# Gated delta rule in a hybrid decoder layer: chunks whose even and odd heads lie in different partition halves

## The chip, the cores and the metric

The kernel runs as one program on the 8 cores of one Trainium2 chip; each core computes one 64-row chunk of the prompt (8 x 64 = 512 rows), one of eight samples of 8 rows, and whatever both need. The metric is the device time of the slowest core in microseconds, the median of several runs.

## The reference

One layer of a hybrid decoder: a combined projection of the input, a convolution branch, a branch with a gated delta rule, a merge, cross-attention over 256 memory tokens and a squared-ReLU MLP. The change touches the delta rule alone, 4 heads with 128-wide keys and values, in chunks of 64 tokens:

```python
qkv, qkv_new = causal_dwconv(qkv_hist, qkv, p['w_short'])      # width 4, then silu
sol = solve_triangular(M, concat([(bc * eG) * kc, bc * vc]))   # M: unit lower, 64 x 64 a chunk
Wc, Uv = sol[..., :DK], sol[..., DK:]                          # "w" and "u" of a chunk
...
def step(S, xs):                                               # one chunk after the other
    U = uv_ - einsum('bhck,bhkv->bhcv', w_, S)
    o = eg_ * einsum('bhck,bhkv->bhcv', q_, S) + einsum('bhij,bhjv->bhiv', aqk_, U)
    S = egc_ * S + einsum('bhck,bhcv->bhkv', kt_, U)
```

The prompt has 8 such chunks in sequence; the sample has one chunk of 8 tokens with its own state.

## The kernel before

**Layout.** Tokens lie on partitions, 128 a tile: tiles 0 to 3 hold the prompt's chunks in pairs (the even chunk in partitions 0 to 63, the odd one in 64 to 127), tile 4 (LAST) the sample's 8 tokens, for all four heads alike. The convolved keys kf and values vf have tokens along the free dimension, per head: 512 prompt columns, then 8 of the sample, then zeros.

**Stages and order.** PLAN, a list by hand, sets the order on every engine: each entry names a stage and the range of its steps, and each bare integer lets that many slices of the large projections (the fill) go between. Every engine walks PLAN through follow() and runs the stages it has a function for. PRODUCTS takes from it the order in which stages use the four PSUM banks 4 to 7 in rotation; a bank is freed for its next user by the semaphore that READERS names for its last one, or else by the stage's own "_taken".

**The stages that the change touches.**
- The head: bdT turns the gate rows beta and decay from columns to tokens by 5 products with the matrix fold (bd_turned on TensorE; the reads of it and the decays ld on VectorE). taps on VectorE does the width-4 convolution of a window (k0 to k3, v0 to v3): per tap one operation over 512 prompt columns (L1767) and one over the sample's 8 (L1768); silu on ScalarE follows.
- wt, the w products: per tile and half, four heads in 64 x 64 quarter tiles, two tiles a bank pair; w_t<-bank on ScalarE (L1603) copies two tiles at a time.
- uv, the u products: per tile, four heads, both halves, one bank for each half ("paired" banks), so 9 banks with the sample; nine copies on ScalarE (values_by_token<-bank, L1609) of 64 x 512.
- aqk, the product of queries and keys. qn before it normalises the queries: on ScalarE a square root (q_root), on VectorE its reciprocal and a product (qn_taken).
- The recurrence. Per chunk c: ws on TensorE (w times state: four heads, each 128 x 64 wide, into one half of a bank), new_u on VectorE (L2022, u = values minus that, 64 x 512), a slice of fill on TensorE, ku on TensorE (keys_to_end times u: four heads, each over all 128 rows, with the other half of u zero), new_state on VectorE (four operations, L2030) and, for four chunks, mem_lo (L2036). sws, so and sku are the same for the sample, o the outputs of the core's own chunk; after them cvn, cvs and cvz finish the convolution branch, on and onz normalise the delta rule's output (onz has the reciprocal of 128 x 288, L2041).

**Fill around the recurrence.** Rows of the gate projections: L740, then L748 with 64-row tiles and L754 with 32-row tiles; from chunk 4 on, slices of the memory's keys and values, L785 (mk, mv). A weight is split into fp32r high and low parts: ScalarE makes w_hi, and ring_lo is made by VectorE (L1738) or, for parts 8 to 12, by POOL (L630), which does so behind the depthwise convolution.

**Loads.** SP issues the loads into a ring of weight buffers. Buffers 4 to 7 come into the ring late and, by JOIN_WAITS, only when what lay there is done with: buffer 6 waits for ku of all chunks and sku, buffer 7 for u_new of all.

Of the kernel before, what the change touches and what calls it, by code (L numbers as in the profile page):

```python
# [50 lines left out]
QT = 3 * HEADS  # L51
BLK = 16
# [75 lines left out]
for _name in FF_ORDER[1:]:  # L128
    for _i in range(4):
# [44 lines left out]
PAIRED = ("d1", "y1", "d2", "y2", "wt", "uv")  # L174
# [15 lines left out]
def build(nc, A):  # L190
# [52 lines left out]
    raw = [at(f"raw{i}", "vb", [P, 526], 2.25 * i) for i in range(2)]  # L243
    rawq = at("rawq", "vb", [P, HEADS, 78], 4.5)
# [7 lines left out]
    ut = [at(f"u{i}", "states", [P, HEADS, P], 4 + 2 * i) for i in range(2)]  # L252
    us = at("u_sample", "states", [P, HEADS, P], 8)
# [120 lines left out]
    def bank_read(stage, i):  # L374
        return [(S(n), per * (i + 1)) for n, per in READERS.get(stage, ((stage + "_taken", 1),))]
# [16 lines left out]
    def half_rows(c):  # L392
        return slice(CHUNK * (c % 2), CHUNK * (c % 2) + CHUNK)

# [67 lines left out]
    N_CONSTS = 10  # L462

    JOIN_WAITS = {4: (("wt", TILES),), 5: (("vt", TILES),), 6: (("ku", CHUNKS), ("sku", 1)), 7: (("u_new", CHUNKS), ("su_new", 1))}
    UV_BANKS = 2 * LAST + 1
# [34 lines left out]
    def _(sp_q):  # L500
# [54 lines left out]
        def caches():  # L555

            sp_q.wait_ge(S("d2"), TILES - 1)
            load(ck[:], A["kT"], "cache_loaded")
            sp_q.wait_ge(S("uv"), UV_BANKS)
            sp_q.wait_ge(S("wt"), TILES)  # L560
            load(cv[:], A["v"], "cache_loaded")
# [8 lines left out]
        store("pdelta", sp[:], (S("state_new"), CHUNKS))  # L570
        store("sdelta_out", ss[:], (S("sstate_new"), 1))
# [12 lines left out]
    def _(pool):  # L584
# [7 lines left out]
        G.memset(kf[:, :, SEQ + DEC_SEQ:], 0.0).then_inc(S("consts"), 1)  # L592
        G.memset(vf[:, :, SEQ + DEC_SEQ:], 0.0).then_inc(S("consts"), 1)
        G.memset(sp[:], 0.0).then_inc(S("consts"), 1)
        G.memset(ut[0][:], 0.0).then_inc(S("consts"), 1)
        G.memset(ut[1][:], 0.0).then_inc(S("consts"), 1)
        G.memset(us[:], 0.0).then_inc(S("consts"), 1)
# [121 lines left out]
    def _(pe):  # L719
# [206 lines left out]
        def bd_turned(i):  # L926
# [3 lines left out]
            pe.wait_ge(S("const_loaded"), 48)  # L930
            for t in range(TILES):
                n = P if t < LAST else DEC_SEQ
                ins = product(out[0:n, 8 * t:8 * t + 8], bdr[:, t * P:t * P + n], fold)
# [33 lines left out]
        def grow(t):  # L967
# [3 lines left out]
            if t == TILES:  # L971

                for k, cols in enumerate((slice(CHUNK, P), slice(0, CHUNK))):
                    for h in range(HEADS):
                        o = (HEADS * k + h) * CHUNK
                        ins = product(out[:, o:o + CHUNK], ld[:, LAST - 1 + k, h:h + 1].broadcast_to([P, P]), triu[:, cols])
# [118 lines left out]
        def w_t(k):  # L1095

            if k % 2:
                return
            if k == LAST:
                out = free("wt", k)  # L1100
                inverse_ready(LAST)
                pe.wait_ge(S("kb_ready"), TILES)
                for h in range(HEADS):
                    ins = product(out[:, h * CHUNK:(h + 1) * CHUNK], kth[half_rows(0), LAST, h], yinv[half_rows(0), LAST, h])
                ins.then_inc(S("wt"), 1)
                return
            outs = free_two("wt", k)
# [11 lines left out]
        def uv(k):  # L1119

            if k % 2:
                return
            t = k // 2
            outs = (free("uv", k),) if t == LAST else free_two("uv", k)
            inverse_ready(t)
            pe.wait_ge(S("vt_taken"), t + 1)
            for h in range(HEADS):
                for c, out in enumerate(outs):
                    rows = half_rows(c)
                    ins = product(out[rows, h * P:(h + 1) * P], yinv[rows, t, h], vb[rows, t, h])  # L1130
            ins.then_inc(S("uv"), len(outs))

        def aqk_(i):
# [3 lines left out]
            for h in range(HEADS):  # L1137
                product(out[:, h * CHUNK:(h + 1) * CHUNK], kf[:, h, tile_cols(LAST - 1)], qf[:, h, 0:OWN])
# [5 lines left out]
        def from_state(out, t, c, state):  # L1144

            rows = half_rows(c)
            return each_head(out[rows], lambda o, h: product(o, wt[:, t, h, rows], state[:, h]))

        def outputs(out, n, state, u_, a, cols):

            for h in range(HEADS):
                o = out[:, h * n:(h + 1) * n]
                product(o, state[:, h], qe[:, h, cols], stop=False)
                ins = product(o, u_[:, h], aqk[:, a, h, 0:n], start=False)
            return ins

        def joins(out, t, u_):

            return each_head(out, lambda o, h: product(o, ktail[:, t, h], u_[:, h]))

        def sws(i):

            out = free("sws", 0)
            pe.wait_ge(S("wt_taken"), TILES)
            from_state(out, LAST, 0, ss).then_inc(S("sws"), 1)
# [9 lines left out]
        def sku(i):  # L1175

            out = free("sku", 0)
            pe.wait_ge(S("consts"), N_CONSTS + 4)
            pe.wait_ge(S("ktail_ready"), TILES)
            joins(out, LAST, us).then_inc(S("sku"), 1)  # L1180

        def ws(c):

            out = free("ws", c)
            pe.wait_ge(S("wt_taken"), 2 * (c // 4) + 2)
# [1094 lines left out]
```

## Time and profile before

| what | value |
|---|---|
| median of 3 runs | 396.57 us (395.92 to 397.12) |
| profiled execution: time / span of the slowest core | 396.79 / 395.0 us |
| spans of the eight cores | 391.9 to 395.0 us |
| busy on the slowest core: TensorE, weight loads, VectorE, ScalarE, POOL | 96%, 73%, 59%, 50%, 24% |
| chain that ended last: TensorE, VectorE, ScalarE, DMA | 72%, 11%, 6%, 3% |
| mean granted clock of TensorE on core 6 and on the others | 0.987; 0.993 to 0.997 |

The page stands for the slowest core. Times within the span are counted from its start on each core; the timelines below are those of core 0. "x8" is a count of records: an fp32 product leaves two. A bracket at a row's end gives the idle time before it on that engine and what ended it.

### The profile page before, as it was taken

What the parts mean: (1) busy time and instruction counts of PE and PEld (TensorE: products, weight loads), DVE (VectorE), ACT (ScalarE), POOL (GpSimd) and SP (SyncE); (2) the same over time, 40 slices, a digit from 0 to 9 for tenths busy, and PEclk for the clock granted to TensorE, in tenths of its full rate; (3) what the DMA queues carried; (4) which work ended last, traced back from release to release, by engine and by line L of the source; (5) the groups of instructions that cost most, each with busy time, mean ns of one, the idle gap of its engine ahead of it and who ended that gap; (6) DMA issues with size and microseconds to landing.
All of it is one profiled execution on the core that took longest, in us unless ns stands there. A gap on an engine that the chain in (4) does not pass through costs nothing.

```text
span 395.0 us, 7940 instructions; the slowest of 8 cores (391.9 to 395.0 us)
## 1 busy us (share of the span) xinstructions
PE 377.9 (96%) x3226; PEld 288.1 (73%) x3226; DVE 232.9 (59%) x426; ACT 197.1 (50%) x344; POOL 96.5 (24%) x119
## 2 busy tenths in 40 slices
PE   8899999999998799999999999999999999999992
PEld 3699999999936498579997365656873776677761
DVE  1668969746673503553354430555148899998954
ACT  2529488646873466003463230433137597776821
POOL 3000000019799999904200000070000000000000
PEclk9999999999999969999999999999999999999998
DMA  6983330785772354663199999993789999999961
GB/s 154 308 286 115 107 108 2 198 289 183 246 260 108 110 158 164 214 212 108 47 309 323 346 335 275 292 315 124 254 259 305 321 331 343 316 328 346 352 72 30
DMA packets 18084, 88.43 MB, mean 224 GB/s; under 512 B 4416, under 2 KB 6720, under 8 KB 8064
## 3 DMA queue, kind: packets, MB, share of 16 engines
q1 hardware_dynamic: 18048, 87.92, 69.4%
q8 instruction: 26, 0.43, 0.4%
q14 instruction: 10, 0.08, 0.1%
HBM read 86.67 MB, written 1.24 MB: 223 GB/s over the span
## 4 chain that ended last, share of the span: by engine, by line
PE 72%; DVE 11%; ACT 6%; issue 3%; DMA 3%; SPq 3%; DVEq 0%; ACTq 0%
PE bank L785 33%; PE bank L924 15%; PE bank L748 9%; PE bank L740 9%; PE bank L754 4%; DMA state_sample<-sdelta 3%; SPq L512 3%; DVE ring_lo L1738 3%; ACT keys_by_token L1517 1%; ACT ff_hi L1426 1%; ACT a_in L1558 1%; ACT h L1444 1%; DVE state L2030 1%; DVE values L1767 1%; PE bank L1310 1%
## 5 line engine op out<-in xcount | busy, mean ns | idle before, releaser
L1738 DVE TENSOR_TENSOR ring_lo<-ring,ff_hi 128x2048 fp32r<-128x2048 f32 x28 | 63.4, 2287 | 6.4 <-ACT ff_hi L1426 6.3
L1426 ACT ACTIVATE ff_hi<-ring 128x2048 fp32r<-128x2048 f32 x28 | 53.2, 1912 | 9.2 <-PE bank L785 8.1
L1426 ACT ACTIVATE w_hi<-ring 128x1024 fp32r<-128x1024 f32 x24 | 24.9, 1053 | 38.7 <-PE bank L785 25.1
L1738 DVE TENSOR_TENSOR ring_lo<-ring,w_hi 128x1024 fp32r<-128x1024 f32 x19 | 25.4, 1348 | 23.0 <-ACT w_hi L1426 22.8
L785 PE MATMUL bank<-x_hi,w_hi 128*128 128x260 f32 x128 | 37.1, 290 | 0.0
L785 PE MATMUL bank<-x_hi,ring_lo 128*128 128x260 f32 x128 | 36.2, 283 | 0.0
L785 PE MATMUL bank<-x_lo,w_hi 128*128 128x260 f32 x128 | 36.1, 282 | 0.0
L623 POOL TENSOR_TENSOR conv_out<-conv_out,conv_tap 128x408 f32<-128x408 f32 x30 | 31.7, 1058 | 2.4
L740 PE MATMUL bank<-x_own,ring 128*128 128x96 f32 (+1 forms) x256 | 30.4, 276 | 0.0
L740 PEld LDWEIGHTS bank<-x_own,ring 128*128 128x128 f32 x256 | 29.5, 192 | 0.2
L619 POOL TENSOR_TENSOR conv_tap<-u,par 128x408 f32<-128x408 f32 x30 | 27.1, 903 | 0.0
L785 PE MATMUL bank<-ff_hi,hidden_hi 128*96 128x512 f32 x64 | 25.5, 398 | 0.0
L785 PE MATMUL bank<-ff_hi,hidden_lo 128*96 128x512 f32 x64 | 25.2, 393 | 0.0
L785 PEld LDWEIGHTS bank<-x_hi,w_hi 128*128 128x128 f32 x128 | 24.1, 188 | 1.3 <-issue 0.8
L785 PE MATMUL bank<-ring_lo,hidden_hi 128*96 128x512 f32 x64 | 25.0, 391 | 0.0
L785 PEld LDWEIGHTS bank<-x_lo,w_hi 128*128 128x128 f32 x128 | 24.1, 188 | 0.0
L785 PEld LDWEIGHTS bank<-x_hi,ring_lo 128*128 128x128 f32 x128 | 24.1, 188 | 0.0
L604 POOL TENSOR_TENSOR a<-a_all,consts 128x256 f32<-128x256 f32 x4 | 2.9, 726 | 82.2 <-DVE a_all L1957 82.2
L2030 DVE SCALAR_TENSOR_TENSOR state<-state,small,bank 128x128 f32<-128x128 f32 x32 | 9.0, 342 | 19.4 <-PE bank L924 19.4
L785 PE MATMUL bank<-w_hi,mem_hi 128*128 128x256 f32 x64 | 18.8, 294 | 0.7 <-DVE ring_lo L1738 0.7
L785 PE MATMUL bank<-mem_hi,w_hi 128*128 128x256 f32 x64 | 19.1, 299 | 0.0
L785 PE MATMUL bank<-ff_hi,h_hi 128*96 128x512 f32 x48 | 19.1, 397 | 0.0
(339 smaller groups left out, 857.5 us busy)
## 6 DMA issues: line engine op xcount, KB each, us to landing
ring<-w SPq DMA_DIRECT2D x75, 1024.0 KB, 7.6
x<-xT SPq DMA_DIRECT2D x4, 544.0 KB, 10.3
ring<-w SPq DMA_DIRECT2D x2, 512.0 KB, 9.6
mem<-memT SPq DMA_DIRECT2D x1, 1024.0 KB, 11.9
cache_k<-kT SPq DMA_DIRECT2D x1, 1024.0 KB, 15.4
cache_v<-v SPq DMA_DIRECT2D x1, 1024.0 KB, 17.8
consts<-cst SPq DMA_DIRECT2D x1, 412.0 KB, 8.7
g<-g SPq DMA_DIRECT2D x1, 288.0 KB
```

The costliest lines, as they stand in the source:

```text
L512: sp_q.dma_start(dst, src).then_inc(S(sem), 16)
L619: G.tensor_tensor(conv_tap[k % 2][:], u[:, :, k:k + CONV_N], taps[:, :, k:k + 1].broadcast_to([P, CT, CONV_N]), mul)\
L623: G.tensor_tensor(cvo[:], cvo[:], conv_tap[k % 2][:], add).then_inc(S("conv_sum"), 1)
L740: ins = T.matmul(out[:, j * P:j * P + n], lhsT=w[:, kb], rhs=rhs(kb), start=(kb == 0), stop=(kb == KB - 1))
L748: T.matmul(out[0][CHUNK * b:CHUNK * (b + 1), 0:PC], lhsT=stationary(kb, 0, OWN), rhs=w[:, PC * b:PC * (b + 1)], start=start, stop=stop)
L754: ins = T.matmul(out[1][32 * b:32 * b + 32, 0:SC], lhsT=stationary(kb, OWN, PAD), rhs=w[:, SC * b:SC * (b + 1)], start=start, stop=stop)
L785: ins = T.matmul(out, lhsT=a, rhs=b, start=(start and i == 0), stop=(stop and i == 2))
L924: return T.matmul(out, lhsT=lhsT, rhs=rhs, start=start, stop=stop)
L1310: ins = T.transpose(out[:, j * P:j * P + PAD], hid_rows[:, a:a + P], ident[0:PAD, 0:PAD])
L1426: A_(high, w, ACT.Copy).then_inc(S("w_hi"), 1)
L1738: TT(low, w, high.bitcast(f32), sub).then_inc(low_made(n)[0], 1)
L2030: ins = STT(state[:, h], state[:, h], eglast[:, t, h, c % 2:c % 2 + 1], bank(stage, c)[:, h * P:(h + 1) * P], mul, add)
```

## The change

**Rows.** For odd heads (h = 1, 3) the prompt's last chunk, 7, is stored in front: chunk c of an odd head lies in half (c + 1) mod 2, in tile (c + 1) // 2 mod 4, while an even head keeps half c mod 2 and tile c // 2; the sample's tokens of an odd head start at partition 64 of tile 4. half_of, tile_of and place_of say so. A chunk's even and odd heads thus always lie in different halves. taps writes odd heads that way: 448 prompt columns in one operation, the last chunk and the sample's part (64 columns each) in the other; a memset and a longer raw1 go with that.

**Products.** ws writes even and odd heads into different halves of one bank and 256 columns of it, alternating between the halves. ku and sku are 8 products in the four quarters of the array (64 rows of keys and u, 64 state rows out), with two banks, one for even and one for odd heads; u is 128 x 256, and no half of it has to be zero. uv puts both chunks of a tile in one bank: five banks rather than nine, in the order UV_ORDER (sample, tile 3, 0, 1, 2), copied by ScalarE as 128 x 256 and four times 128 x 512. The sample's wt uses two banks.

**Around it.** bdT has 11 products with half of fold each. READERS frees qn's bank at q_root. In PLAN a skip entry between wt and uv goes, and 6 slices instead of 4 stand before cvz and onz.

```diff
-        ("wt", 0, 5), ("skip", 2, 3), ("uv", 0, 9), ("aqk", 0, 1), ("sws", 0, 1), ("ws", 0, 1), 1, ("so", 0, 1), ("ku", 0, 1), ("sku", 0, 1), 1]
+        ("wt", 0, 6), ("uv", 0, 5), ("aqk", 0, 1), ("sws", 0, 1), ("ws", 0, 1), 1, ("so", 0, 1), ("ku", 0, 2), ("sku", 0, 2), 1]
...
-    PLAN += [("ku", _c, _c + 1), 1]
-PLAN += [("on", 0, 1), 1, ("cvn", 0, 1), 1, ("cvs", 0, 1), 4, ("cvz", 0, 1), ("onz", 0, 1)]
+    PLAN += [("ku", 2 * _c, 2 * _c + 2), 1]
+PLAN += [("on", 0, 1), 1, ("cvn", 0, 1), 1, ("cvs", 0, 1), 6, ("cvz", 0, 1), ("onz", 0, 1)]
...
-           "sku": (("sstate_new", 1),), "kt": (("kth", 1),), "sc": (("att_exp", 1),)}
+           "sku": (("sstate_new", 1),), "qn": (("q_root", 1),), "kt": (("kth", 1),), "sc": (("att_exp", 1),)}
...
+        def half_of(c, h):
+            return (c + h) % 2
+        def tile_of(c, h):
+            return c // 2 if h % 2 == 0 or c == CHUNKS else (c + 1) // 2 % LAST
...
+            def turn(t, rows, side, a):
+                o = 8 * t + 4 * side
+                return product(out[rows, o:o + 4], bdr[:, a:a + rows.stop - rows.start], (fold_even, fold_odd)[side])
...
+            out = free("uv", k)
+            p = UV_ORDER[k]
...
+            for c in ((CHUNKS,) if p == LAST else (2 * p, 2 * p + 1)):
+                for h in range(HEADS):
+                    t, rows = place_of(c, h)
+                    o = (2 * (c % 2) + h // 2) * P
+                    ins = product(out[rows, o:o + P], yinv[rows, t, h], vb[rows, t, h])
...
-            return each_head(out[rows], lambda o, h: product(o, wt[:, t, h, rows], state[:, h]))
+            for h in range(HEADS):
+                t, rows = place_of(c, h)
+                pair = h // 2
+                ins = product(out[rows, pair * P:(pair + 1) * P], wt[:, t, h, slice(0, CHUNK) if t == LAST else rows], state[:, h])
...
-            return each_head(out, lambda o, h: product(o, ktail[:, t, h], u_[:, h]))
+            for pair in range(HEADS // 2):
+                for half in range(2):
+                    for side in range(2):
+                        h, dims = 2 * pair + side, half_rows(half)
+                        t, rows = place_of(c, h)
+                        ins = product(outs[side][dims, pair * P:(pair + 1) * P], ktail[rows, t, h, dims], u_[rows, pair])
```

The instructions of TensorE from the last w tile (keys_by_token times inverse_t) to the query-key product, before and after:

```order
L924 MATMUL bank<-inverse_t,keys_by_token 128x64 [waits kb_ready,y_first_act,wt_taken]
L924 MATMUL bank<-inverse_t,keys_by_token 128x64 x3
L924 MATMUL bank<-values_by_token,inverse_t 64x128 [waits y2_taken,vt_taken,wt_taken]
L924 MATMUL bank<-values_by_token,inverse_t 64x128 x7
...
L924 MATMUL bank<-values_by_token,inverse_t 64x128 [waits vt_taken,y_first_act,uv_taken]
L924 MATMUL bank<-values_by_token,inverse_t 64x128 x3
L924 MATMUL bank<-queries,keys 128x64 [waits qn_taken,uv_taken]
```

```order
L946 MATMUL bank<-inverse_t,keys_by_token 64x64 [waits y_first_act,kb_ready,wt_taken]
L946 MATMUL bank<-inverse_t,keys_by_token 64x64 x7
L946 MATMUL bank<-values_by_token,inverse_t 64x128 [waits y2_taken,y_first_act,vt_taken,wt_taken]
L946 MATMUL bank<-values_by_token,inverse_t 64x128 x3
...
L946 MATMUL bank<-values_by_token,inverse_t 64x128 [waits uv_taken]
L946 MATMUL bank<-values_by_token,inverse_t 64x128 x7
L946 MATMUL bank<-queries,keys 128x64 [waits qn_taken,uv_taken]
```

The sample's four u products move from the end to the front, and only the last tile's eight wait for a copy of ScalarE (uv_taken) instead of five tiles' worth.

TensorE around the state update of chunk 1 (u_106 times keys_to_end), before and after; ring_50 and ring_54 are weight buffers of the fill, x_own the core's rows:

```order
L924 MATMUL bank<-u_106,keys_to_end 128x128 [waits u_new,so_taken]
L924 MATMUL bank<-u_106,keys_to_end 128x128 x3
L754 MATMUL bank<-ring_50,x_own 32x256 x8
L924 MATMUL bank<-state,w_t 64x128 [waits state_new,wt_taken]
L924 MATMUL bank<-state,w_t 64x128 x3
L748 MATMUL bank<-ring_54,x_own 64x512 [waits w_loaded5]
L748 MATMUL bank<-ring_54,x_own 64x512 x3
```

```order
L946 MATMUL bank<-u_106,keys_to_end 64x128 [waits u_new,sstate_new,state_new]
L946 MATMUL bank<-u_106,keys_to_end 64x128 x7
L776 MATMUL bank<-ring_50,x_own 32x256 x8
L946 MATMUL bank<-state,w_t 64x128 [waits state_new,sstate_new]
L946 MATMUL bank<-state,w_t 64x128 x3
L770 MATMUL bank<-ring_54,x_own 64x512 [waits w_loaded5]
L770 MATMUL bank<-ring_54,x_own 64x512 x3
```

The order of stages and slices is the same; the state update is eight quarter products instead of four full ones, and it and the next w product wait for states where they waited for other readers of their banks.

## Rows read from the trace of the kernel before

**Rows 1.** Spans and mean granted clocks by core.

```profile
core 0: 392.7 us, clock 0.996
...
core 6: 395.0 us, clock 0.987
```

**Rows 2.** The page, chain of waits by engine.

```profile
PE 72%; DVE 11%; ACT 6%; issue 3%; DMA 3%; SPq 3%; DVEq 0%; ACTq 0%
```

**Rows 3.** Stretches, core 6: length, TensorE's busy time (records), granted clock, DMA share, GB/s.

```profile
135.00:140.00 5.00, 3.33 (x136) 0.91 0.01 3
140.00:145.00 5.00, 5.00 (x48) 0.50 0.49 151
```

**Rows 4.** The same stretches on core 0.

```profile
135.00:140.00 5.00, 3.10 (x118) 1.00 0.00 0
140.00:145.00 5.00, 4.39 (x70) 1.00 0.69 169
```

**Rows 5.** Timeline, core 0, TensorE, recurrence: start, duration, operation, shape, records.

```profile
173.53 1.06 PE L924 MATMUL bank<-u,keys_to_end 128*128 128x128 f32 x8
...
175.94 1.09 PE L924 MATMUL bank<-state,w_t 128*64 128x128 f32 x8
...
178.50 1.06 PE L924 MATMUL bank<-u,keys_to_end 128*128 128x128 f32 x8
```

**Rows 6.** Timeline, core 0, TensorE, a product in two column halves.

```profile
87.42 1.62 PE L924 MATMUL bank<-keys 128*64 128x64 f32 x48
```

**Rows 7.** Timeline, core 0, TensorE, w and u products.

```profile
134.42 1.16 PE L924 MATMUL bank<-inverse_t,keys_by_token 64*64 64x64 f32 x64
...
137.26 2.19 PE L924 MATMUL bank<-inverse_t,keys_by_token 64*64 64x64 f32 x72 [1.68 <-DVE queries L1992]
...
139.68 1.96 PE L924 MATMUL bank<-values_by_token,inverse_t 64*64 64x128 f32 x32 [0.22 <-ACT w_t L1603]
...
145.20 1.95 PE L924 MATMUL bank<-queries,keys 128*128 128x64 f32 x16
```

**Rows 8.** Timeline, core 0, ScalarE, copies of w and u.

```profile
135.71 1.02 ACT L1603 ACTIVATE w_t<-bank 128x1024 f32<-128x1024 f32 x1 [1.68 <-PE bank L924]
...
140.80 5.52 ACT L1609 ACTIVATE values_by_token<-bank 64x512 f32<-64x512 f32 x9 [0.93 <-PE bank L924]
```

**Rows 9.** Timeline, core 0, TensorE and VectorE, two early steps of the recurrence.

```profile
158.19 1.16 PE L924 MATMUL bank<-u,keys_to_end 128*128 128x128 f32 x8
...
159.28 1.07 PE L754 MATMUL bank<-ring,x_own 128*32 128x256 f32 x16
159.39 1.13 DVE L2030 SCALAR_TENSOR_TENSOR state<-state,small,bank 128x128 f32<-128x128 f32 x4 [2.12 <-PE bank L924]
...
160.66 0.95 PE L924 MATMUL bank<-state,w_t 128*64 128x128 f32 x7 [0.31 <-DVE state L2030]
...
163.37 1.16 PE L924 MATMUL bank<-u,keys_to_end 128*128 128x128 f32 x8
```

**Rows 10.** Timeline, core 0, POOL's low weights and the first memory slice.

```profile
163.54 5.12 POOL L630 TENSOR_TENSOR ring_lo<-ring,w_hi 128x1024 fp32r<-128x1024 f32 x2
...
171.99 0.39 PE L785 MATMUL bank<-mem_hi,w_hi 128*128 128x256 f32 x1
```

**Rows 11.** Timeline, core 0, the head: decay turn, last value taps, keys by token.

```profile
25.84 1.08 PE L924 MATMUL bank<-consts,bdr 128*128 128x8 f32 x10
...
62.13 0.75 DVE L1767 SCALAR_TENSOR_TENSOR values<-raw,par,values 128x512 f32<-128x512 f32 x1
...
64.16 1.09 PE L965 MATMUL bank<-consts,keys_by_token 128*128 128x128 f32 x8 [0.47 <-DVE keys_by_token L1935]
```

**Rows 12.** Timeline, core 0, behind the recurrence.

```profile
205.08 1.95 DVE L2041 RECIPROCAL rms_root<-rms_root 128x288 f32<-128x288 f32 x1
...
209.26 0.39 PE L785 MATMUL bank<-w_hi,mem_hi 128*128 128x256 f32 x1 [0.69 <-DVE ring_lo L1738]
```

More of the change, by code:

```diff
@@ L51 @@
 QT = 3 * HEADS
+RAW = 2 * QH + SEQ + DEC_SEQ
 BLK = 16
@@ L930, in bd_turned @@
             pe.wait_ge(S("const_loaded"), 48)
+            fold_even, fold_odd = (fold.rearrange("p (i s) -> p s i", s=2)[:, s] for s in range(2))
+            def turn(t, rows, side, a):
+                o = 8 * t + 4 * side
+                return product(out[rows, o:o + 4], bdr[:, a:a + rows.stop - rows.start], (fold_even, fold_odd)[side])
             for t in range(TILES):
-                n = P if t < LAST else DEC_SEQ
-                ins = product(out[0:n, 8 * t:8 * t + 8], bdr[:, t * P:t * P + n], fold)
+                turn(t, slice(0, P if t < LAST else DEC_SEQ), 0, t * P)
+                if 0 < t < LAST:
+                    turn(t, slice(0, P), 1, t * P - CHUNK)
+            turn(0, half_rows(0), 1, SEQ - CHUNK)
+            turn(0, half_rows(1), 1, 0)
+            ins = turn(LAST, slice(CHUNK, CHUNK + DEC_SEQ), 1, SEQ)
             ins.then_inc(S("bdT"), 1)
@@ L971, in grow @@
             if t == TILES:
-                for k, cols in enumerate((slice(CHUNK, P), slice(0, CHUNK))):
+                for k in range(2):
                     for h in range(HEADS):
                         o = (HEADS * k + h) * CHUNK
-                        ins = product(out[:, o:o + CHUNK], ld[:, LAST - 1 + k, h:h + 1].broadcast_to([P, P]), triu[:, cols])
+                        at_tile, cols = place_of(CHUNKS - 1 + k, h)
+                        ins = product(out[:, o:o + CHUNK], ld[:, at_tile, h:h + 1].broadcast_to([P, P]), triu[:, cols])
                 ins.then_inc(S("grow"), 1)
@@ L1119, in uv @@
         def uv(k):
[L1121 to L1131, printed above, removed]
+            out = free("uv", k)
+            p = UV_ORDER[k]
+            if k == 0:
+                for t in range(TILES):
+                    inverse_ready(t)
+                pe.wait_ge(S("vt_taken"), TILES)
+            for c in ((CHUNKS,) if p == LAST else (2 * p, 2 * p + 1)):
[3 more added lines that the diff above has]
+                    ins = product(out[rows, o:o + P], yinv[rows, t, h], vb[rows, t, h])
+            ins.then_inc(S("uv"), 1)
         def aqk_(i):
@@ L1898, in bd_turned @@
             src = bank("bdT", 0)
-            V.tensor_copy(bd[:, 0:LAST], heads(src[:, 0:8 * LAST], 8))
-            own(V.tensor_copy(bd[0:DEC_SEQ, LAST], src[0:DEC_SEQ, 8 * LAST:8 * TILES]))
+            for s in range(2):
+                of_side = bd.rearrange("p t (i s) -> p t s i", s=2)[:, :, s]
+                own.step(V.tensor_copy(of_side[:, 0:LAST], heads(src[:, 0:8 * LAST], 8)[:, :, 4 * s:4 * s + 4]))
+                rows = slice(CHUNK * s, CHUNK * s + DEC_SEQ)
+                own.step(V.tensor_copy(of_side[rows, LAST], src[rows, 8 * LAST + 4 * s:8 * LAST + 4 * s + 4]))
+            own.wait()
             own(TT(sp0, bd[:, :, 4:8], over(par[:, PAR["dt_bias"]:PAR["dt_bias"] + 4], TILES), add))
@@ L1916, in softplus @@
             own(TT(ld[:, 0:LAST], sp0[:, 0:LAST], over(nega, LAST), mul))
-            TT(ld[0:DEC_SEQ, LAST], sp0[0:DEC_SEQ, LAST], nega[0:DEC_SEQ], mul).then_inc(S("gate_dve"), 1)
+            by_side = [a.rearrange("p (i s) -> p s i", s=2) for a in (ld[:, LAST], sp0[:, LAST], nega)]
+            for s in range(2):
+                rows = slice(CHUNK * s, CHUNK * s + DEC_SEQ)
+                ins = TT(*(a[rows, s] for a in by_side), mul)
+            ins.then_inc(S("gate_dve"), 1)
         def gg(i):
```

177 lines of the change are left out of this document (108 added, 69 removed).

## The prediction, made before the changed kernel was run

> **What bounds the kernel now.** I read the view of the cores first: core 6 is the slowest, 395.0 us at a mean clock of 0.987, while core 0 ends at 392.7 us at 0.996 [rows 1]. The page then says that TensorE carries 72% of the chain of waits [rows 2]. So work taken off TensorE shortens the kernel wherever nothing else ends later; the question is where something does. The stretches show why core 6 is late: from 140 to 145 us its granted clock is 0.50, the 1.2 GHz level, with TensorE busy all the time [rows 3], while core 0 does the same work at 1.00 [rows 4]. Before it fell, the engine had been idle for much of the preceding stage on both cores. I therefore work the sum out on core 0, at the full clock, and come back to core 6 at the end.
>
> The change lies in three places: the w and u products (134 to 145 us on core 0), the eight steps of the recurrence (148 to 191 us), and the head of the program, where the shifted layout is made.
>
> **How fast tiles run.** A product of fp32 leaves two records. In the recurrence as it stands a state update (ku, 4 products, 8 records) and the twelve records behind it take 175.94 - 173.53 = 2.41 us, a w product (ws, 8 records) and twelve records 178.50 - 175.94 = 2.56 us [rows 5]; the twelve take about 1.43, so ku costs 0.98 and ws 1.13, near 0.115 per record of 128 columns with the whole array or one column half. Two column halves in turn: 48 records of 64 columns in 1.62 us with their tail, some 32 ns each, so about 60 for 128 columns [rows 6]. Four quarter tiles in turn, each row half with a bank of its own: 64 records of 64 columns in 1.16 us, 16 to 18 ns each, so about 33 for 128 columns [rows 7]. The new ws uses the second pattern: 8 x 0.06 = 0.48. The new ku has 16 smaller records in the third: 16 x 0.033 = 0.53. Each saves 0.45 at least, 0.55 where the switch between shapes is counted in.
>
> **Part 1, w and u products: -1.8 us.** Today the third pair of w tiles waits 1.68 us for the queries' reciprocal, because the bank is freed by qn_taken [rows 7]. Now q_root, the square root ahead of that reciprocal, frees it. So w runs from 134.42 to about 136.5; the fifth pair waits for the first copy on ScalarE (135.71 + 1.02, [rows 8]) and ends at 137.25; the second copy ends at 137.75 and the u products start at 137.9. They are 72 records as before. Two diagonal tiles in turn take 1.96 us for 32 today, with a tail of about 0.2 behind the last, so 55 ns each: 4.0 us, end 141.8. The nine copies on ScalarE (5.52 us, 0.61 each [rows 8]) become four of the same width and a shorter one, but the first bank to be reused is that of the last tile copied: the copies of the third and fourth tile start when the last product is out, 142.1, and end at 143.3. The query-key product behind starts at 143.4 instead of 145.20 [rows 7]. TensorE idles 1.5 us there, a new wait that replaces two smaller ones.
>
> Both row halves now write one bank at once, in different partitions; today they write two banks, and no row of before shows the new case. Bounds: nothing, or no overlap at all, 72 x 0.055 = +4.0 us. I take nothing, as the rows nearest to it [rows 7] run at the tiles' pace whatever the bank.
>
> The Trainium skill speaks against this: TensorEngine Tiling (Array Packing), Restrictions and Gotchas, says that different row tiles cannot access the same PSUM bank at the same time and that software has to see to it. By that rule the overlap of the u products would be lost; it is the first rival below.
>
> **Part 2, the first products: -1.8 us.** sws, ws, ku and sku of the first step follow each other on TensorE with slices between them and no wait: 4 x 0.45.
>
> **Part 3, steps 1 to 3: -2.9 us.** Here VectorE sets the end. From one ws to the next is 5.2 us: ws and the slice behind it (160.66 to 163.37), ku (1.09 to the next slice at 159.28), VectorE's four state operations 0.11 later (159.39, 1.13), 0.14 to the next ws, for which TensorE waits 0.31 [rows 9]. Afterwards it is ws 0.5, slice 1.8, ku 0.45, tail and semaphore 0.25, state 1.13, 0.14: 4.25, so 0.95 less in each of three steps. The slice under the state operations (16 records, 1.0 us) no longer covers them, TensorE idles 0.5 in each step: the saved ku shows in full, but nothing beyond it. VectorE's u operation changes from 64 x 512 to 128 x 256 elements and is shorter; the slice of 1.8 us hid it before and does so now.
>
> **Part 4, the first memory slice: -0.45 and +1.25 us.** ws of step 4 saves its 0.45; by then TensorE is 7.0 us ahead, and the slice behind it, at 171.99 before, could start at 165.0. Its low weights are made on POOL behind the convolution, which doesn't move: two of them from 163.54 in 5.12 us, the first ready at 166.1 [rows 10]. It starts at 166.25.
>
> **Part 5, steps 4 to 7: -3.4 us.** From ws to ws is 4.97 us with no wait (2.41 + 2.56, [rows 5]). The new sum on TensorE is 0.5 + 1.43 + 0.5 + 1.43 = 3.86; by VectorE it is ws 0.5, slice 1.43, ku 0.45, 0.25, 1.13, 0.14 = 3.9. The two are level, 1.0 less a step: 0.5 to the ws of step 5, 1.0 for each of two steps, 0.9 for the rest with the last ku.
>
> The loads behind go with it: by JOIN_WAITS, the SP queue holds the load into buffer 6, and all behind that, for the last ku, so they start as much earlier as that ends.
>
> **Part 6, behind the recurrence: -0.7 us.** The normalised output (onz) and the convolution's silu (cvz) move two slices later. Today the reciprocal of 1.95 us and its two followers stand on VectorE ahead of a ring_lo, for which TensorE waits 0.69 [rows 12]. Behind that ring_lo, they have two memory slices of 2.9 us before branch_conv needs them.
>
> **Part 7, the head: +1.35 us.** The decay turn has 11 products instead of 5. Ten records take 1.08 us [rows 11], so the three further full ones, six records, cost 0.65 and two halves and a small one about 0.3: +0.95, on a TensorE that does not idle there. Bounds: 0.3 if the small ones overlap, 1.3 if each costs a full one. The odd heads' taps on VectorE: per pair 512 + 8 elements become 448 + 128, which at 0.75 for 512 is 0.05 to 0.08 more in each of four pairs; with a memset and its wait, some 0.1 to 0.2, about +0.4 a head. Only v1 is in the way, ahead of the keys for which TensorE already waits 0.47 [rows 11]; the others stand before idle VectorE time.
>
> **Sum.** -1.8 - 1.8 - 2.9 - 0.45 + 1.25 - 3.4 - 0.7 + 1.35 = -8.45 us. The profiled execution took 396.79 us, 1.79 around its span; the median of the runs is 396.57. If a core loses its clock in the u products again, as core 6 did, that core keeps its lateness: 396.57 - 8.45 = 388.1 us. If none does, the next cores, at 393.2 us and below, set the end: about 386.3.
>
> **Rivals.**
> 1. The u products of two row halves in one bank don't overlap. For it: no row shows such a pair. Against: the partitions differ. Price: +4.0 on part 1, 392.1 us. The rule of the Trainium skill's TensorEngine Tiling (Array Packing), Restrictions and Gotchas, speaks for it.
> 2. The new ku doesn't get its four tiles and runs in two (16 x 0.06 = 0.96, as now): the change does half of what it says. Against it are the quarter tiles of [rows 7]. Nine times 0.45 is lost, 392.2 us.
> 3. Others end last in the steps: VectorE's subtraction for the memory stands between the state and u and slows down while POOL works, and POOL's low weights may be later than 166.1. Half a microsecond for each of four steps, 390.1 us.
> 4. Slower: the clock falls and stays low. Where: from the w products to step 3, where TensorE gets new idle time (1.5 us ahead of the query-key product, 0.5 a step). At 1.2 GHz work bound by TensorE takes twice as long, so from 17 us of such work on the whole gain is gone, and with 20 us the time is 398. For it: core 6 [rows 3]. Against: the other idle stretches shrink, core 0 kept its clock with 3.10 us busy of 5 [rows 4], and so it did in the steps that waited 0.31.
>
> **How the numbers follow.** Forecast, with or without a core at the lower clock: 0.67. Rival 1: 0.08, rival 2: 0.08, rival 3: 0.11, rival 4: 0.04; 0.02 for something else that is slower. The range goes from 385.0 (no core falls, and the head costs its lower bound) to 392.3, which takes in rivals 1 to 3. A measurement of this kernel can tell about 0.3%, 1.2 us, from no change. The forecast and rivals 1 to 3 are all below 395.4: faster 0.92. Slower is rival 4, less the part of it that ends level, and the unknown: 0.05. Within 0.3%: 0.03.
>
> **What the profile will show.** Part 1: a w stage without the wait of 1.68, u records at 55 ns and a wait ahead of the query-key product for ScalarE; at 110 ns rival 1 holds. Parts 2 to 5: ku as 16 records within 0.6 us, ws to ws at 4.25 and then 3.9, and a wait for POOL at the first memory slice. Part 6: no idle TensorE before the last memory product's ring_lo. Part 7: 22 records in the decay turn, and 0.9 us of waiting ahead of the last keys. Wrong would be a ku at 1 us, or a gap that grows by more than 0.5 us behind it.

## The result: faster by 0.9% where 2.1% was forecast

The changed kernel takes 393.04 us (median of 6 runs, 392.06 to 394.02) against 396.48 of the kernel before, a ratio of 0.991 (95% interval 0.989 to 0.993). The forecast was 388.1 us, the range 385.0 to 392.3. The profiled execution took 393.1 us, 1.9 around its span. Three executions of the versions below fell into a slower state, in which the cores of one die show a lower granted clock (432.2 us in e12_ku4, 430.0 and 441.2 in e14_gap), and no median here holds them.

The view of the cores, after, answers [rows 1]:

```profile
core 0: 389.0 us, clock 0.986
core 1: 388.2 us, clock 0.989
core 2: 391.2 us, clock 0.982
...
core 6: 385.3 us, clock 0.993
...
die 0 (median of its cores): 389.1 us, clock 0.986
die 1 (median of its cores): 386.3 us, clock 0.993
```

Before, one core of eight was late; now it is half of them, and they are later. Over 29 runs of the kernel before, on three chips, and the 6 of the changed one, cores with a mean granted clock of 0.993 or more end at 392.5 us before and 386.0 after (medians): 6.5 us gained at the full clock. The slowest core of a run ends at 394.7 before and 391.1 after, 2.2 and 5.1 us behind those. So 2.9 of the 6.5 us go back to the clock. 53 of 232 cores were below a mean of 0.99 before (23%), 24 of 48 after (50%). Nine later runs of the kernel before move its two medians to 392.7 and 394.5 us, which would make it 3.3 of 6.7.

The page's busy time and chain, after (before: 377.9 us, and [rows 2]):

```profile
PE 372.3 (95%) x3318; PEld 279.4 (71%) x3318; DVE 232.2 (59%) x433; ACT 194.8 (50%) x340; POOL 95.7 (24%) x119
...
PE 77%; DVE 9%; ACT 6%; issue 3%; DMA 3%; SPq 0%; DVEq 0%; ACTq 0%
```

**Where the time went at the full clock.** Core 6 kept its clock in the stretches that the change touches. Its timeline of TensorE, after:

```profile
24.80 2.09 PE L946 MATMUL bank<-consts,bdr 128*128 128x4 f32 x22
...
134.78 1.84 PE L946 MATMUL bank<-inverse_t,keys_by_token 64*64 64x64 f32 x106
137.19 0.81 PE L946 MATMUL bank<-inverse_t,keys_by_token 64*64 64x64 f32 x38 [0.56 <-issue]
138.95 4.15 PE L946 MATMUL bank<-values_by_token,inverse_t 64*64 64x128 f32 x72 [0.96 <-ACT w_t L1653]
144.29 1.95 PE L946 MATMUL bank<-queries,keys 128*128 128x64 f32 x16 [1.19 <-ACT values_by_token L1665]
...
168.96 0.67 PE L946 MATMUL bank<-u,keys_to_end 64*64 64x128 f32 x16
...
184.00 0.67 PE L946 MATMUL bank<-u,keys_to_end 64*64 64x128 f32 x16
```

Against core 0 before, each stretch from the start of one row to the start of the next:

| stretch | before | after | difference | forecast |
|---|---|---|---|---|
| decay turn to w products | 108.58 | 109.98 | +1.40 | +1.35 |
| w products to query-key product | 10.78 | 9.51 | -1.27 | -1.8 |
| query-key product to fifth ku (chunk 4) | 28.33 | 24.67 | -3.66 | -3.9 |
| fifth ku to last ku | 16.65 | 15.04 | -1.61 | -3.4 |
| last ku to the end | 202.5 | 201.3 | -1.2 | -0.7 |

The ends of the last two stretches before are a last ku at 190.18 and the span of 392.7. The sum is -6.3 us, from one core of each kernel; the two spans differ by 7.4, as the decay turn, the first row, comes 1.0 us earlier on this core. The forecast of the third line is its parts 2 to 4, -1.8 - 2.9 - 0.45 + 1.25; of the fourth, part 5 with the last ku's own share, which is in the fifth line here.

**Where the clock fell.** The stretches of cores 2 and 0, after; columns as in [rows 3]:

```profile
core 2: us, PE busy (x), PEclk, DMA share, GB/s
25.00:30.00 5.00, 5.00 (x44) 0.90 0.74 265
145.00:150.00 5.00, 3.81 (x40) 0.85 1.00 313
150.00:155.00 5.00, 5.00 (x23) 0.50 0.56 229
...
core 0: us, PE busy (x), PEclk, DMA share, GB/s
...
145.00:150.00 5.00, 5.00 (x31) 0.66 0.48 192
170.00:175.00 5.00, 5.00 (x42) 0.69 0.22 90
```

There are three places after: behind the decay turn at 25 to 35 us, behind the u products at 145 to 155, and behind the first memory slice at 165 to 175. Before, only the second was seen, and earlier ([rows 3]: 140 to 145).

### The profile page after: what moved, and what is told of

Same layout as the page of the kernel before. It is cut to its first block, busy times and chain, and to the rows that moved or that the text cites. A ratio compares the mean times of both kernels' runs of the same rounds, so it can differ in the third digit from the quotient of the medians.

```text
span 391.2 us, 8124 instructions; the slowest of 8 cores (385.3 to 391.2 us)
## 1 busy us (share of the span) xinstructions
PE 372.3 (95%) x3318; PEld 279.4 (71%) x3318; DVE 232.2 (59%) x433; ACT 194.8 (50%) x340; POOL 95.7 (24%) x119
## 4 chain that ended last, share of the span: by engine, by line
PE 77%; DVE 9%; ACT 6%; issue 3%; DMA 3%; SPq 0%; DVEq 0%; ACTq 0%
PE bank L807 38%; PE bank L946 13%; PE bank L770 10%; PE bank L762 9%; PE bank L776 4%; DMA x<-xT 3%; DVE ring_lo L1794 2%; ACT keys_by_token L1566 1%; ACT ff_hi L1475 1%; ACT a_in L1607 1%; PE bank L835 1%; ACT h L1493 1%; DVE state L2117 1%; PE bank L1359 1%; DVE values L1840 1%
## 5 line engine op out<-in xcount | busy, mean ns | idle before, releaser
L807 PEld LDWEIGHTS bank<-x_hi,ring_lo 128*128 128x128 f32 x128 | 24.9, 194 | 0.0
L807 PEld LDWEIGHTS bank<-x_lo,w_hi 128*128 128x128 f32 x128 | 24.9, 194 | 0.0
L807 PE MATMUL bank<-ff_hi,h_lo 128*96 128x512 f32 x48 | 18.9, 393 | 0.0
```

Of the source, the lines that this page charges most:

```text
L807: ins = T.matmul(out, lhsT=a, rhs=b, start=(start and i == 0), stop=(stop and i == 2))
```

## The experiments

The theory was that each place has its own cause in the change: the head its 22 narrow records, the second the new wait ahead of the query-key product, the third the wait ahead of the first memory slice. The rival was that the clock falls by chance. Ratios are to the kernel before on the same chip. The runs lie on several chips, whose medians of the kernel before differ by up to 0.9 us, so across rows the ratios compare better than the medians. "Falls" counts the cores of eight, in the profile of each run, with a granted clock of 0.95 or less in some stretch of 5 us there.

| run | median us | ratio (95%) | falls 20-40 | 130-160 | 160-180 |
|---|---|---|---|---|---|
| before | 396.5 | | 0 | 2 | 0 |
| after | 393.0 | 0.991 (0.989-0.993) | 2 | 3 | 2 |
| e1_cover | 392.6 | 0.991 (0.989-0.992) | 3 | 5 | 1 |
| e2_memlo | 390.5 | 0.986 (0.985-0.987) | 3 | 2 | 0 |
| e3_both | 391.0 | 0.987 (0.985-0.989) | 2 | 5 | 0 |
| e4_idle | 394.4 | 0.996 (0.994-0.997) | 3 | 8 | 0 |
| e5_aqk | 391.9 | 0.989 (0.987-0.991) | 4 | 3 | 0 |
| e6_bd | 390.6 | 0.985 (0.983-0.987) | 0 | 4 | 0 |
| e7_best | 390.5 | 0.984 (0.983-0.986) | 0 | 7 | 0 |
| e9_bdmem | 389.1 | 0.981 (0.980-0.983) | 0 | 5 | 0 |
| e10_fill | 390.1 | 0.984 (0.981-0.986) | 0 | 3 | 0 |
| e13_qn | 389.7 | 0.982 (0.978-0.986) | 0 | 5 | 0 |
| e14_gap | 389.8 | 0.983 (0.979-0.986) | 0 | 4 | 0 |
| e8_uvord, one run | 393.1 | | 2 | 4 | 3 |
| e11_wsord, one run | 393.9 | | 4 | 7 | 4 |
| e12_ku4, one run | 393.1 | | 4 | 5 | 2 |

Cores 2 and 5 of e14_gap also fell at 10 to 20 us, ahead of all that was changed, and no other core of any profile did; that profiled execution took 392.6 us.

### The wait ahead of the query-key product

**e1_cover** moves one slice of fill:

```diff
-("skip", 1, 2), 1, ("wt", 0, 6), ("uv", 0, 5), ("aqk", 0, 1)
+("skip", 1, 2), ("wt", 0, 6), ("uv", 0, 5), 1, ("aqk", 0, 1)
```

> One slice of fill (16 records, 1.07 us) is moved from ahead of the w products to behind the u products, where TensorE stood 1.19 us before the query-key product. Theory A (the new idle time ahead of the query-key product is what lets the clock fall there): no core or one falls below 0.9 between 143 and 155 us, cores at the full clock end at 384.5 to 385.5 us instead of 385.3 to 386.7, and the median is about 390. Theory B (the clock falls by chance, or for work done earlier): the full-clock cores gain the same 1.0 us, but two to four of eight cores still fall between 143 and 155 us, and the median is 392 or more.

The new wait was covered and nothing gained: 392.6 us, five falls. Timeline of TensorE, core 5 of e1_cover:

```profile
135.53 2.07 PE L946 MATMUL bank<-inverse_t,keys_by_token 64*64 64x64 f32 x122
139.42 0.70 PE L946 MATMUL bank<-inverse_t,keys_by_token 64*64 64x64 f32 x22 [1.81 <-issue]
140.95 5.72 PE L946 MATMUL bank<-values_by_token,inverse_t 64*64 64x128 f32 x72 [0.83 <-ACT w_t L1653]
146.60 1.07 PE L776 MATMUL bank<-ring,x_own 128*32 128x256 f32 x16
```

On cores at the full clock the w products began up to 1.0 us earlier (134.06 us on core 0, 135.04 in after); this core had fallen at the head. It stood 1.81 us in their middle, for nothing that the profile shows (0.56 on core 6 of after); the fall came one stage earlier, in the u products (5.72 us instead of 4.15). What they stand for shows in after itself. Timeline of core 4, and its DMA queue for instructions from 136.5 to 136.75 us (packets, MB, share of the engines):

```profile
136.04 1.84 PE L946 MATMUL bank<-inverse_t,keys_by_token 64*64 64x64 f32 x106
138.84 0.80 PE L946 MATMUL bank<-inverse_t,keys_by_token 64*64 64x64 f32 x38 [0.95 <-issue]
```

```profile
q8 instruction: 1, 0.02, 23.4%
```

A packet of 0.02 MB of instructions passes here. On cores 4, 5 and 6 of after such a packet came at about 136.6, 135.8 and 134.6, and work went on behind the same record (106) at 138.84, 138.14 and 137.19, each time 2.2 to 2.6 us later. On the other five cores it came 0.5 to 1.0 us ahead of the first w product, and there was no such gap. I read this as a wait for code; no run took the packet itself away. The other versions bear it out. The gap moves with the number of records ahead of it: behind record 106 in after, 122 where one slice of 16 records has moved behind (e1_cover, e3_both), 118 where the decay turn has 12 records fewer (e6_bd, e7_best, e9_bdmem, e10_fill, e14_gap). And in e9_bdmem it ends 2.2 to 2.8 us behind a packet on all eight cores. Before, the 1.68 us of waiting for the queries came behind record 64, and no such gap shows.

**e4_idle** lengthens the wait instead:

```diff
             out = free("aqk", 0)
+            pe.wait_ge(S("mem_hi"), 1)
             pe.wait_ge(S("qn_taken"), 1)
```

> The opposite dose: the query-key product also waits for the high part of the memory on ScalarE (mem_hi), so TensorE stands there for about 3.1 us instead of 1.19. Theory A: six or more of eight cores fall to the lower clock at 145 to 155 us, and the median rises by more than the 1.9 us of waiting, to 397 or more. Theory B: the same number of cores falls as in the changed kernel (two to four of eight) and the median rises by 1.9 us to about 395.

All eight cores fell, as theory A has it, but the median rose by 1.4 us (1.7 by the ratios), not 4, nearer to theory B's 1.9: the first memory slice, later now, no longer waited (on core 0 the step to the fifth ku took 4.2 us, where after had 4.9 and more), so the third place was spared. Core 5 of e4_idle, timeline and stretch:

```profile
146.74 3.55 PE L946 MATMUL bank<-queries,keys 128*128 128x64 f32 x16 [3.03 <-issue]
```

```profile
145.00:150.00 5.00, 3.26 (x16) 0.67 1.01 306
```

**e5_aqk** puts the query-key product ahead of the u products:

```diff
-("uv", 0, 5), ("aqk", 0, 1), ("sws", 0, 1)
+("aqk", 0, 1), ("uv", 0, 5), ("skip", 2, 3), ("sws", 0, 1)
```

> The query-key product goes ahead of the u products (with one skipped bank behind them), so it no longer waits for ScalarE's last copy. Theory A (idle TensorE ahead of that product makes the clock fall): the wait of 1.19 us is gone and no new one of its length takes its place, the full-clock cores gain 1.0 to 1.5 us, at most one of eight cores falls between 140 and 155 us, median about 390. Theory B (the falls do not depend on that wait): two to four of eight cores fall between 140 and 155 us all the same and the median is about 392.

The wait of 1.19 us is gone, the median 1.1 us lower, but three cores fell, now in the query-key and u products, as theory B has it. So behind a wait of 3.03 us ahead of that product every core fell (e4_idle), but the wait of 1.19 is not needed for a fall. The gap in the w products does not decide it either: over the eight versions that keep the wait of 1.19 and the early freeing of the bank, 24 of 51 cores with the gap fell at 130 to 160 us, and 10 of 13 without it; in after itself the three that fell are without. And 9 of these 34 had fallen in the u products, ahead of the wait (u in 5.8 to 6.2 us).

### The first memory slice

**e2_memlo** takes mem_lo out of the steps:

```diff
             TT(dst[:], values_of(c), heads(bank(stage, i)[:, 0:2 * P]), sub).then_inc(S(sem), 1)
+            if stage == "ws" and c == 0:
+                for part in range(MEM_PARTS - 1):
+                    mem_low(part)
...
-            if stage == "ku" and c < MEM_PARTS:
+            if stage == "ku" and c == 0:
+                mem_low(MEM_PARTS - 1)
```

mem_low(part) is the subtraction as it stood, of one quarter.

> VectorE's four subtractions for the memory (mem_lo) go from behind the state updates 0 to 3 to behind the first u (three of them) and behind the first state update (one). Theory A: the wait of 0.6 to 1.9 us ahead of the first memory slice goes, the step from the fourth to the fifth state update falls from 4.9 to 5.6 us to about 4.4, the falls of the clock at 165 to 175 us go (two of eight cores had one), those at 145 us stay; median 391.5 to 392.5. Theory B (POOL's low weights, ready near 166 us, set that slice, not mem_lo): the wait stays at 0.5 us or more and the median stays within 0.5 of 393.0.

Core 0 of after, timeline of VectorE, POOL and TensorE:

```profile
162.51 0.94 DVE L2123 TENSOR_TENSOR mem_lo<-mem,mem_hi 128x512 fp32r<-128x512 f32 x1
...
164.33 4.66 POOL L652 TENSOR_TENSOR ring_lo<-ring,w_hi 128x1024 fp32r<-128x1024 f32 x2
...
166.82 2.71 DVE L2123 TENSOR_TENSOR mem_lo<-mem,mem_hi 128x512 fp32r<-128x512 f32 x1
...
169.64 0.50 PE L807 MATMUL bank<-mem_hi,w_hi 128*128 128x256 f32 x1 [1.93 <-issue]
```

The fourth mem_lo takes 2.71 us instead of 0.94 while POOL makes its low weights, and TensorE starts the slice 0.1 us behind its end. The Trainium skill, SBUF — State Buffer, Who interferes with whom, says that a VectorE instruction with two SBUF inputs contends with a GpSimd instruction that reads SBUF; these rows agree. With mem_lo early (core 4 of e2_memlo: three parts in 3.42 us, hidden, and one) the step from the fourth to the fifth ku is 4.2 to 4.7 us on seven cores, 5.5 on the core that comes first and waits 1.2 us for POOL there, instead of 4.9 to 7.4:

```profile
148.60 3.42 DVE L2113 TENSOR_TENSOR mem_lo<-mem,mem_hi 128x512 fp32r<-128x512 f32 x3
153.51 0.81 DVE L2113 TENSOR_TENSOR mem_lo<-mem,mem_hi 128x512 fp32r<-128x512 f32 x1
```

No core fell at 160 to 180 us, here or in any version with mem_lo early (0 of 56 cores; 12 of 64 in the others of the new layout). The wait alone does not settle it: in e5_aqk, with mem_lo where it was, cores 0 and 5 waited 1.9 us there, like cores 0 and 3 of after, and no core fell; nor did any in e6_bd, with waits up to 1.1. The median is 2.5 us lower (2.1 by the ratios), more than theory A gave. **e3_both** adds e1's edit and is no better, 391.0 us, and five cores fall at 130 to 160, as theory B has it:

> Both edits together: the slice moved behind the u products, and mem_lo early. Theory A: nearly no core falls between 140 and 180 us, what is left is the head; full-clock cores end at 383.5 to 384.5 us and the median is 387 to 389. Theory B: cores fall all the same, median 391 or more.

### The head

**e6_bd** has the decay turn in 5 products, and VectorE moves the odd heads' columns:

```diff
             for t in range(TILES):
+                n = P if t < LAST else DEC_SEQ
+                ins = product(out[0:n, 8 * t:8 * t + 8], bdr[:, t * P:t * P + n], fold)
...
+            own.step(V.tensor_copy(odd[hi, 0:LAST], from_odd[lo, 0:LAST]))
+            own.step(V.tensor_copy(odd[lo, 1:LAST], from_odd[hi, 0:LAST - 1]))
+            own.step(V.tensor_copy(odd[lo, 0], from_odd[hi, LAST - 1]))
```

> The decay turn goes back to 5 products with the whole fold; VectorE moves the odd heads' columns to the other partition half in six small copies instead of four. Theory A (the 22 narrow records cost 1.0 us and let the clock fall behind them, as on two or three of eight cores in every profile of the new layout and on none in that of before): the stretch from the decay turn to the first keys by token takes 33.5 us instead of 34.5, no core falls at 25 to 35 us, median 391.0 to 391.8. Theory B (the falls at the head are chance): the same 1.0 us on full-clock cores, but two or three cores still fall at 25 to 35 us, median about 392.

Timeline of core 0 of e6_bd, to be held against the row of 2.09 us above:

```profile
26.46 1.08 PE L946 MATMUL bank<-consts,bdr 128*128 128x8 f32 x10
```

From the decay turn to the first keys by token it is 33.5 us again on all cores (34.5 after, 36.0 on a core that falls), and none falls. Over all profiles the 22 records were followed by a fall at the head on 27 of 72 cores, the 10 records on 0 of 56. The median is 390.6, 2.4 us lower: more than the 1.0 us of TensorE's time. A fall costs 1.5 more; none at 160 to 180 us in this profile may be chance, as mem_lo is where it was.

### The edits together

**e7_best** is e2, e5 and e6; **e9_bdmem** e2 and e6; **e10_fill** is e9 with another slice of fill behind the u products:

```diff
-("uv", 0, 5), ("aqk", 0, 1), ("sws", 0, 1), ("ws", 0, 1), 1, ("so"
+("uv", 0, 5), 1, ("aqk", 0, 1), ("sws", 0, 1), ("ws", 0, 1), ("so"
```

> Three mends together: the query-key product ahead of the u products, the decay turn in 5 products, mem_lo early. Theory A: nearly all cores keep their clock from 20 to 190 us, full-clock cores end at 382.5 to 384 us, median 385.5 to 387.5. Theory B (a fall comes back elsewhere): at least two of eight cores fall somewhere and the median is 389 or more.

> The two mends that worked, together: the decay turn in 5 products and mem_lo early; the query-key product stays behind the u products. Theory A (falls at the head come from the narrow records, those at 165 to 175 us from the wait for mem_lo, and both mends add up): no core falls at 20 to 40 us or at 160 to 180 us, two to four of eight fall between 140 and 155 us, full-clock cores end at 384 to 385 us, median 388.5 to 389.5. Theory B (falls that are taken away at one place come back at another): median stays at 390 to 391.

> As the run before, and the slice of fill that follows the first w times state (8 records of 512 columns, 1.8 us) goes between the u products and the query-key product, where TensorE stood 1.19 us. Nothing else moves. Theory A (that wait is what lets the clock fall at 143 to 155 us): at most one of eight cores falls there, median 387 to 388. Theory B (the fall comes from the whole stretch of small tiles and gaps from the w products on): two or more of eight cores fall, now inside that slice or ahead of it, and the median stays at 388.5 to 389.5.

e9_bdmem is the best, 389.1 us, 1.9% under the kernel before and 1.0% under the changed one (0.981 against 0.991); the median is the one of theory A, and five cores fell at 130 to 160 us where it had two to four. e7_best came as theory B: with the query-key product in front, seven cores fell, in that product or the u products behind it. Core 5 of e7_best:

```profile
136.69 0.73 PE L946 MATMUL bank<-inverse_t,keys_by_token 64*64 64x64 f32 x26 [0.95 <-issue]
138.30 2.66 PE L946 MATMUL bank<-queries,keys 128*128 128x64 f32 x16 [0.89 <-ACT w_t L1643]
140.89 6.71 PE L946 MATMUL bank<-values_by_token,inverse_t 64*64 64x128 f32 x72
```

The core that kept its clock, 4, gained next to nothing either: from the first w product to the second ku it took 20.5 us, core 1 of e9_bdmem 20.7. TensorE comes to the recurrence before VectorE has done with mem_lo, and waits:

```profile
152.96 0.66 PE L946 MATMUL bank<-state,w_t 128*64 128x128 f32 x8 [0.66 <-DVE state L2121]
```

e10_fill missed too, for the same reason. TensorE had no wait ahead of the query-key product, but came to the recurrence before VectorE had done with mem_lo, and waited there 0.85 us (1.77 on core 0, which kept its clock); of its three falls, two reached past 150 us. Core 5 of e10_fill:

```profile
148.65 4.24 DVE L2108 TENSOR_TENSOR mem_lo<-mem,mem_hi 128x512 fp32r<-128x512 f32 x3
...
154.07 1.12 PE L946 MATMUL bank<-state,w_t 128*64 128x128 f32 x8 [0.85 <-DVE state L2121]
```

**e13_qn** and **e14_gap** undo one step each, in e9_bdmem:

```diff
-           "sku": (("sstate_new", 1),), "qn": (("q_root", 1),), "kt": (("kth", 1),), "sc": (("att_exp", 1),)}
+           "sku": (("sstate_new", 1),), "kt": (("kth", 1),), "sc": (("att_exp", 1),)}
```

```diff
-("cvs", 0, 1), 6, ("cvz", 0, 1), ("onz", 0, 1)
+("cvs", 0, 1), 4, ("cvz", 0, 1), ("onz", 0, 1)
```

> The version with both mends (389.1 us), with one step of the change undone: the bank of the queries' product is freed by the finished queries again, not by the square root ahead. Theory A (freeing it early only exchanged the wait of 1.68 us for the wait of 0.66 to 1.2 us that the profile puts down to nothing, behind which a packet of code is loaded): the stretch from the w products to the query-key product grows by 0.5 to 1.0 us, the unexplained wait is gone, as many cores fall at 135 to 155 us as without it (two to five of eight), median 389.6 to 390.1. Theory B (a longer single wait lets the clock fall on more cores): six or more of eight fall there and the median is 391 or more. By the prediction's own term the step is worth 1.8 us with the wait ahead of the query-key product, so 390.9.

> The version with both mends, with four slices instead of six ahead of the convolution's silu and the normalised output (cvz, onz). By the prediction's term TensorE waits 0.7 us for a ring_lo again and the median rises to 389.6 to 390.0. If that wait is covered otherwise, 389.1 within 0.3.

Core 5 of e13_qn, and core 0 of e14_gap:

```profile
137.88 1.41 PE L946 MATMUL bank<-inverse_t,keys_by_token 64*64 64x64 f32 x80 [1.67 <-DVE queries L2071]
```

```profile
202.54 0.39 PE L807 MATMUL bank<-w_hi,mem_hi 128*128 128x256 f32 x1 [0.70 <-DVE ring_lo L1784]
```

In e13_qn the wait for the queries is back, the unexplained one is gone, and from w to query-key product it takes 10.5 us where e9_bdmem takes 9.6 to 9.9 (cores at the full clock up to there): freeing the bank early is worth 0.65 to 0.95 us, the gap included, and five cores fall with or without it. In e14_gap the wait of 0.70 is back and the median 0.7 us higher (0.5 by the ratios). Both medians alone lie within the intervals; the rows decide.

### Tiles and order

**e8_uvord** and **e11_wsord** change the order of heads, in uv and in from_state; **e12_ku4** changes the tiles of ku, in joins:

```diff
-                for h in range(HEADS):
+                for h in (0, 2, 1, 3):
```

```diff
             for pair in range(HEADS // 2):
-                for half in range(2):
...
-                        ins = product(outs[side][dims, pair * P:(pair + 1) * P], ktail[rows, t, h, dims], u_[rows, pair])
+                    ins = product(outs[side][:, pair * P:(pair + 1) * P], ktail[rows, t, h], u_[rows, pair])
```

> The u products of the changed kernel in another order: heads 0, 2, 1, 3 instead of 0, 1, 2, 3, so that products of the same partition half stand next to each other; same products, same bank. If row halves overlap in one bank and alternating is what gives it, the 72 records take 6 us or more instead of 4.15. If they don't overlap in one bank (the first rival of the prediction), or the order doesn't matter, they take 4.1 to 4.3 us.

> w times state in the order of heads 0, 2, 1, 3, so that column halves no longer alternate; shapes and counts as in the changed kernel. If alternating is what makes them run at the same time, ws takes 0.8 to 1.0 us to the next slice instead of 0.59; if the shape alone sets the pace, 0.55 to 0.65.

> The state update as 4 products of 64 rows by 128 columns of the array (8 records) instead of 8 quarter products (16 records); even and odd heads still lie in different row halves and banks. If two row halves overlap, ku takes 0.5 us or less to the next slice instead of 0.59. If they run one after the other, it takes 0.8, as in the kernel before.

One row each of e8_uvord (core 4), e11_wsord and e12_ku4 (core 5), the latter two with the slice that follows:

```profile
139.11 4.59 PE L946 MATMUL bank<-values_by_token,inverse_t 64*64 64x128 f32 x72 [0.96 <-ACT w_t L1653]
```

```profile
176.25 0.66 PE L946 MATMUL bank<-state,w_t 128*64 128x128 f32 x8
176.85 0.39 PE L807 MATMUL bank<-mem_hi,w_hi 128*128 128x256 f32 x1
```

```profile
174.08 0.72 PE L946 MATMUL bank<-u,keys_to_end 64*128 64x128 f32 x8
174.72 0.39 PE L807 MATMUL bank<-mem_hi,w_hi 128*128 128x256 f32 x1
```

The order costs the u products 0.44 us and ws nothing (0.60 to the next slice, 0.59 in after): neighbours need not alternate. Both expectations for e8 missed, between 4.3 and 6. ku in two row tiles takes 0.64, in four quarters 0.59, in the whole array 0.81: between the two expectations, so the halves seem to overlap in part, and quartering adds little. The order in e8 still leaves every second neighbour in the other half.

## Why the prediction was wrong, by its own steps

**The step that failed most** is the sentence on the clock, "that core keeps its lateness", and with it rival 4. They let the clock be as before, or fall and stay low from 17 us of work on. What came lies between: falls of a few microseconds, on half of the cores instead of a quarter, at three places instead of one. I had named the new idle time (1.5 us ahead of the query-key product, measured 1.19) and set it against idle time that goes, as if the two cancelled. The slowest of eight cores sets the time, so what counts is how likely any core is to fall: 2.2 us behind the full clock became 5.1. That is 2.9 of the 5 us missed. The head I had costed for its time alone. Two of the places are shown by an edit behind which no core fell there any more: the head by e6_bd, the first memory slice by e2_memlo. The place between them stays open.

**Part 5 was mis-sized**: -3.4 forecast, -1.6 measured. The split of 2.41 and 2.56 us [rows 5] gave twelve records 1.43 us and ku all the rest, 0.98. The next row of before shows where ku ends:

```profile
174.34 0.36 PE L785 MATMUL bank<-mem_hi,w_hi 128*128 128x256 f32 x1
```

So ku took 174.34 - 173.53 = 0.81 and the twelve records 1.60. In after (core 5):

```profile
174.09 0.67 PE L946 MATMUL bank<-u,keys_to_end 64*64 64x128 f32 x16
174.68 0.39 PE L807 MATMUL bank<-mem_hi,w_hi 128*128 128x256 f32 x1
...
176.31 0.66 PE L946 MATMUL bank<-state,w_t 128*64 128x128 f32 x8
176.90 0.39 PE L807 MATMUL bank<-mem_hi,w_hi 128*128 128x256 f32 x1
```

ku takes 0.59, ws 0.59, the slices 1.63. A step falls from 4.97 to 4.43 us instead of 3.9: ku gives 0.2, ws 0.4, and the slices take 0.1 back, for a cause that no run shows.

**Part 1**: -1.8 forecast, -1.7 to -2.1 on five cores and -0.9 to -1.3 on the three with the gap. The wait of 1.68 is gone and the one ahead of the query-key product came as written, but the gap that I read as a wait for code took part of it back on those. It was not in the sum, and in most of the later versions all eight cores have it. The u records run at 4.15 / 72 = 58 ns (55 forecast), so rival 1 fell. The Trainium skill's rule on PSUM banks (TensorEngine Tiling (Array Packing), Restrictions and Gotchas) would have taken the overlap away; this trace doesn't agree, for two row halves that write different partitions of one bank. What no overlap at all would cost, no run shows: e8_uvord, at 0.44 us, changes only which products are neighbours.

**Parts 2 to 4** came out together (-3.66 against -3.9; ws to ws 4.31 against 4.25), yet part 4 for another reason at one point: POOL's low weights did not set the first memory slice alone; the last mem_lo did, slowed by POOL, which is rival 3's mechanism. It cost 0.6 to 1.9 us in one step, not 0.5 in four, and that the sum of the three parts comes so near is in part luck.

**Part 6** held: the wait of 0.69 is gone, and e14_gap brings it back. **Part 7** held in time (+1.40 against +1.35), not in what follows from it. Rival 2 fell: ku is 16 records in 0.59 us. The figure of 386.3 for no core at the lower clock is 386.5 by its own terms (393.2 + 1.79 - 8.45); that bears on no step.

## What to carry to other kernels

Where the slowest of several cores sets the time, price a new gap or run of small tiles by its own time, and ask as well on how many cores the clock may fall behind it. Count the falls over all cores before and after, not the mean. Before taking an array product's cost from a step, look for the row in which the next work starts; a remainder that is given to one product hides the time of the others. And when a wait goes, ask what it had been covering: here, it seems, a load of code.

## What the runs showed that was not expected

The clock can fall behind narrow products without any idle row: 22 records in 2.09 us at the head, then falls on 27 of 72 cores, and none on 56 with 10 records (core 2 of after: TensorE busy 5.00 of 5 us, clock 0.90). Whether the number of records, their width or their 2 us does it, no run separates. Code arrives in packets of 0.02 MB, and small tiles seem to outrun it, by 0.2 to 2.0 us. What decides which cores fall between 130 and 160 us stays open: the five versions without the new wait ahead of the query-key product (e1, e3, e5, e7, e10) had three to seven falls there, the others of the new layout two to eight.
